# Norm weights by partition at rounding, more raw slots, one power per tile, and a split last gate in an eight-core encoder layer

**Profiler page.** One profiled execution on the slowest core, in us unless ns is written; L12 is line 12 of the kernel. 1 busy time (PEld: TensorE's weight loads), 2 busy tenths in 40 slices (PEclk: granted clock), 3 DMA queues, 4 the chain that ended last, 5 costly groups with the idle time before them and its releaser, 6 DMA issues.

```text
span 453.8 us, 6362 instructions; the slowest of 8 cores (449.0 to 453.8 us)
## 1 busy us (share of the span) xinstructions
PE 425.2 (94%) x2392; PEld 362.3 (80%) x2392; DVE 320.3 (71%) x422; ACT 257.4 (57%) x356; POOL 27.8 (6%) x60
## 2 busy tenths in 40 slices
PE   1999899999999999999999999998999999987893
PEld 0889677988888889879898899986788888866782
DVE  2737999988886553437524554488998998878894
ACT  3765776586853332324313243487589777666493
POOL 0029300000000000000000000010000000000000
PEclk9999999999999999999999999999999999999898
DMA  7999789999781010311003112899999999999921
GB/s 210 337 322 333 240 240 289 321 251 292 209 272 48 3 46 1 92 48 46 1 1 92 48 46 74 260 251 319 334 339 316 321 336 333 326 311 334 337 85 46
DMA packets 25805, 92.04 MB, mean 203 GB/s; under 512 B 2992, under 2 KB 3248, under 8 KB 25776
## 3 DMA queue, kind: packets, MB, share of 16 engines
q1 hardware_dynamic: 25776, 91.64, 64.0%
HBM read 91.11 MB, written 0.52 MB: 202 GB/s over the span
## 4 chain that ended last, share of the span: by engine, by line
PE 62%; DVE 5%; DMA 4%; issue 2%; ACT 1%; POOL 0%; POOLq 0%; ACTq 0%; DVEq 0%
PE banks L1130 55%; DMA w_raw<-in_stream_dram 4%; PE banks L1304 3%; PE banks L1153 3%; DVE w_lo L836 2%; PE banks L1282 1%; DVE v L879 1%; DVE probs L1016 1%; ACT w_hi L664 0%; DVE wt_lo L836 0%; DVE probs L955 0%; ACT v L696 0%; POOL shifted L600 0%; ACT y L828 0%; DVE o_nat L1037 0%
## 5 line engine op out<-in xcount | busy, mean ns | idle before, releaser
L836 DVE TENSOR_TENSOR w_lo<-w_raw,w_hi 128x1024 fp32r<-128x1024 f32 x148 | 175.1, 1219 | 23.6 <-ACT w_hi L664 23.1
L664 ACT CAST w_hi<-w_raw 128x1024 fp32r<-128x1024 f32 x148 | 150.0, 1051 | 33.2 <-DMA w_raw<-in_stream_dram 24.7
L1130 PE MATMUL banks<-w_hi,h_hi 128*128 128x256 f32 (+1 forms) x304 | 92.6, 305 | 0.6 <-ACT w_hi L664 0.3
L1130 PE MATMUL banks<-w_hi,h_lo 128*128 128x256 f32 (+1 forms) x304 | 91.2, 300 | 0.0
L1130 PE MATMUL banks<-w_lo,h_hi 128*128 128x256 f32 (+1 forms) x304 | 91.1, 300 | 0.0
L1130 PEld LDWEIGHTS banks<-w_hi,h_hi 128*128 128x128 f32 x304 | 58.1, 191 | 4.2 <-issue 2.5
L1130 PEld LDWEIGHTS banks<-w_hi,h_lo 128*128 128x128 f32 x304 | 58.1, 191 | 2.0
L1130 PEld LDWEIGHTS banks<-w_lo,h_hi 128*128 128x128 f32 x304 | 58.1, 191 | 1.6
L879 DVE SCALAR_TENSOR_TENSOR v<-banks,x_rstd,v 128x256 fp32r<-128x256 f32 x32 | 14.0, 478 | 38.4 <-ACT v L696 38.2
L696 ACT ACTIVATE v<-banks,x_rstd 128x256 fp32r<-128x256 f32 x32 | 13.4, 469 | 46.0 <-PE banks L1130 45.1
L1130 PE MATMUL banks<-h_hi,w_hi 128*128 128x512 f32 x96 | 38.0, 396 | 0.0
(11 more groups left out here) (211 smaller groups left out, 718.4 us busy)
## 6 DMA issues: line engine op xcount, KB each, us to landing
w_raw<-in_stream_dram SPq DMA_DIRECT2D x148, 512.0 KB, 11.8
xt_tile<-in_xt_dram SPq DMA_DIRECT2D x8, 512.0 KB, 11.7
x_tile<-in_x_dram SPq DMA_DIRECT2D x8, 512.0 KB, 14.3
gain_mix<-in_g_mix_dram SPq DMA_DIRECT2D x1, 512.0 KB, 17.5
gate_f<-in_b_branch_gate_dram SPq DMA_DIRECT2D x1, 512.0 KB, 18.6
distance<-const_distance_dram SPq DMA_DIRECT2D x1, 512.0 KB, 8.8
gate_a<-in_b_branch_gate_dram SPq DMA_DIRECT2D x1, 512.0 KB, 9.5
x_own<-in_x_dram SPq DMA_DIRECT2D x1, 512.0 KB, 3.5
```

The costliest lines, as they stand in the source:

```text
L664: nc.scalar.copy(w_hi_buf[at][:], w_raw[RAW_HOME[j][0]][:]).then_inc(w_hi, 1)
L836: return nc.vector.tensor_tensor(dst, src, hi.bitcast(F32), ALU.subtract)
L1130: ins = nc.tensor.matmul(out_ap, a, b, start=first and q == 0, stop=last and q == 2)
```

**Starting point.**

| what | value |
|---|---|
| time, median of 3 runs | 455.6 us (455.19 to 455.95) |
| time of the profiled execution | 455.61 us |
| its span, slowest core | 453.8 us |
| TensorE busy | 425.2 us (94%) |
| VectorE busy | 320.3 us (71%) |
| ScalarE busy | 257.4 us (57%) |
| GpSimd busy | 27.8 us (6%) |
| DMA queue of the kernel | 91.64 MB, 64.0% of 16 engines' span |

**Task.**

```python
h = rmsnorm(x, g_mix)
u = h @ w_in                                  # [fourier | q | k | v]
y_f = fourier_mix(u_f) @ w_fourier_out        # real part of a 2-D DFT, 8 groups of 128 channels
y_a = diff_attention(q, k, v, lam, slopes, g_subln, lam_init) @ w_attn_out   # 8 heads
gates = sigmoid(h @ w_branch_gate + b_branch_gate)
x = x + (gates[0] * y_f + gates[1] * y_a) @ w_o
h2 = rmsnorm(x, g_ffn)
x = x + (silu(h2 @ w_ffn_gate) * (h2 @ w_ffn_up)) @ w_ffn_down      # D_FF = 2816
h3 = rmsnorm(x, g_ple)
x = x + sigmoid(h3 @ w_ple_gate) * (p @ w_ple_proj)
return rmsnorm(x, g_final)
```

**Modification.**

- The weights of the norms `g_mix`, `g_ffn` and `g_ple` are no longer rows: they lie as columns in `cols`, and are applied after the transposes, where channels are partitions, by the rounding itself (`scaled_hi`, `scaled_lo`), in four instructions of 128 columns where one of 512 stood. The loads of three rows of 512 KB and the six multiplications of VectorE with them go; ScalarE copies the Fourier sums to `a_nat`.
- The freed space makes raw slots: one at 132 K from the scores of the last head but one, another at 136 K from the last scores, one at 4 K after the last values, and five more (160, 144, 168, 148, 152 K) around the last product of attention.
- GpSimd makes one power per token tile; VectorE makes the root by a reciprocal and the ratio.
- The last gate's second half is made in pieces of 384 and 128 columns, in banks of their own, and its sigmoid, products and sums of squares follow in pieces. ScalarE issues the store of the first half.
- The order of steps in the opening and in the pairs of heads is rewritten, and the limits on how far weights are rounded ahead (`HI_LIMIT`, `LO_LIMIT`) have more entries.

```diff
+LAST_PIECES = ((0, HALF, 2), (HALF, D - P, 3), (D - P, D, 6))
 OPENING = [
-    ("V", 0, 0), ("V", 0, 1), ("RT", 0), ("PS", 0), ("PS", 1), ("PS", 2), ("PS", 3), ("RT", 1), ("Q", 0, 0),
-    ("PS", 4), ("Q", 0, 1), ("AT", 0), ("Q", 1, 0), ("AT", 1), ("Q", 1, 1), ("U", 0, 0), ("U", 0, 1), ("U", 1, 0),
+    ("V", 0, 0), ("V", 0, 1), ("PS", 0), ("PS", 1), ("RT", 0), ("PS", 2), ("PS", 3), ("RT", 1), ("Q", 0, 0),
+    ("PS", 4), ("Q", 0, 1), ("Q", 1, 0), ("AT", 0), ("AT", 1), ("Q", 1, 1), ("U", 0, 0), ("U", 0, 1), ("U", 1, 0),
...
 RAW_POOL = [(88 + 4 * r, None, None, None) for r in range(RAW_SLOTS)]
-RAW_POOL += [(at, LAST_S, ("score_done", 2 * HEADS), None) for at in (184, 188)]
-RAW_POOL += [(at, LAST_V, ("v_done", 4 * PAIRS), None) for at in (8, 12, 16, 20)]
+RAW_POOL += [(132, ("S", HEADS - 2), ("score_done", 2 * HEADS - 2), None)]
+RAW_POOL += [(at, LAST_S, ("score_done", 2 * HEADS), None) for at in (136, 184, 188)]
+RAW_POOL += [(at, LAST_V, ("v_done", 4 * PAIRS), None) for at in (4, 8, 12, 16, 20)]
+RAW_POOL += [(160, ("T", HEADS - 1, 1), ("t_done", 2 * HEADS), ("PG", 0, 0))]
+RAW_POOL += [(at, ("PV", HEADS - 1), ("pv_done", HEADS), until) for at, until in
+             ((144, None), (168, None), (148, ("D", NJ - 1, 0)), (152, ("D", NJ - 1, 0)))]
...
                 sp.wait_ge(score_done, 2 * HEADS)
                 sp.dma_start(x_own[:], x[0]).then_inc(late_in, 16)
-                sp.dma_start(gain_ffn[:], g_ffn).then_inc(late_in, 16)
                 sp.dma_start(p_raw[:], p).then_inc(late_in, 16)
-                sp.dma_start(gain_ple[:], g_ple).then_inc(late_in, 16)
                 sp.dma_start(gain_final[:], g_final).then_inc(late_in, 16)
...
-            sp.dma_start(gain_mix[:], g_mix).then_inc(gain_in, 16)
...
-            for n, t in enumerate(X_ORDER):
+            for t in X_ORDER:
                 pool.wait_ge(x_sqd if t in SQUARES_DVE else x_sq, SQ_AT[t] + 1)
                 inverse_rms(x_rstd[:, t:t + 1], x_mean[:, t:t + 1], eps_col[:], x_inv)
-                if t >= HALVES:
-                    pool.wait_ge(x_inv, n + 1)
-                    nc.gpsimd.tensor_tensor(x_sign[:, t - HALVES:t - HALVES + 1], x_rstd[:, t:t + 1],
-                                            sign_in[:, t - HALVES:t - HALVES + 1], ALU.mult).then_inc(x_signs, 1)
-                else:
-                    nc.gpsimd.tensor_tensor(x_root[:, t:t + 1], shifted[:, n:n + 1], half_col[:], ALU.pow).then_inc(x_roots, 1)
-                    pool.wait_ge(x_signs, t + 1)
-                    pool.wait_ge(x_roots, t + 1)
-                    nc.gpsimd.tensor_tensor(x_ratio[:, t:t + 1], x_sign[:, t:t + 1], x_root[:, t:t + 1], ALU.mult)\
-                        .then_inc(x_ratios, 1)
...
+            def scaled_hi(dst, src, gains, done):
+                for f in range(4):
+                    ins = nc.scalar.activation(dst[:, f, :], src[:, f * P:(f + 1) * P], ACT.Copy, scale=gains[:, f:f + 1])
+                ins.then_inc(done, 1)
...
+            def scaled_lo(lo, src, gains, hi, done):
+                for f in range(4):
+                    ins = nc.vector.scalar_tensor_tensor(lo[:, f, :], src[:, f * P:(f + 1) * P], gains[:, f:f + 1],
+                                                         hi[:, f, :].bitcast(F32), ALU.mult, ALU.subtract)
+                ins.then_inc(done, 1)
...
             def comb(t):
+                dve.wait_ge(x_inv, X_ORDER.index(t) + 1)
+                nc.vector.reciprocal(x_root[:, t:t + 1], x_rstd[:, t:t + 1]).then_inc(x_roots, 1)
+                dve.wait_ge(x_roots, t + 1)
+                nc.vector.scalar_tensor_tensor(x_ratio[:, t:t + 1], x_root[:, t:t + 1], sign_in[:, t:t + 1],
+                                               x_rstd[:, HALVES + t:HALVES + t + 1], ALU.mult, ALU.mult).then_inc(x_ratios, 1)
                 dve.wait_ge(x_ratios, t + 1)
...
                     nc.vector.tensor_tensor(x1[:, half(c)], turn_bank(("O", c)), x_own[:, half(c)], ALU.add)\
                         .then_inc(turn_read, 1)
-                    dve.wait_ge(turn_read, TURN["O", c] + 1)
-
-                    nc.vector.tensor_tensor(xg[:, half(c)], x1[:, half(c)], gain_ffn[:, half(c)], ALU.mult)\
-                        .then_inc(xg_done, 1)
...
+            def last_columns(s):
+                for lo, hi, at in LAST_PIECES[1:]:
+                    cols_of = slice(lo - HALF, hi - HALF)
+                    for q in range(COUNT[s]):
+                        w_his, w_los = chunk(FIRST[s] + q, HALF)
+                        for i in range(2):
+                            k = 2 * (COUNT[s] * s[2] + q) + i
+                            ins = passes(bank(at, 0, hi - lo), x2t_hi[:, k, :], x2t_lo[:, k, :], w_his[:, i, cols_of],
+                                         w_los[:, i, cols_of], k == 0, k == KT - 1)
+                        if hi == D:
+                            ins.then_inc(chunk_done, 1)
+                    if hi != D and s[2] == 1:
+                        ins.then_inc(gate_done, 1)
```

More of the change, by code:

```diff
@@ L110 @@
 OPENING = [
[2 rows of a table removed]
[2 rows of a table added]
     ("QT", 0), ("U", 1, 1), ("QT", 1), ("UT", 0), ("V", 0, 2), ("UT", 1), ("G", 0, 0), ("G", 0, 1), ("G", 1, 0),
     ("CH", 0), ("G", 1, 1), ("F", 0, 0), ("F", 0, 1), ("S", 0), ("V", 0, 3), ("F", 1, 0), ("F", 1, 1),
+]
+FIRST_PAIR = [
+    ("T", 0, 0), ("S", 1), ("G", 2, 0), ("T", 0, 1), ("G", 2, 1), ("K", 2, 0), ("T", 1, 0), ("PV", 0), ("OS", 0),
+    ("K", 2, 1), ("T", 1, 1), ("K", 3, 0), ("ON", 0), ("S", 2), ("PV", 1), ("OS", 1), ("K", 3, 1), ("ON", 1),
+]
+PAIR = [
+    ("T", 0, 0), ("V", 0, 0), ("S", 1), ("T", 0, 1), ("V", 0, 1), ("V", 0, 2), ("V", 0, 3), ("K", 2, 0), ("PV", 0),
+    ("T", 1, 0), ("OS", 0), ("K", 2, 1), ("ON", 0), ("T", 1, 1), ("K", 3, 0), ("S", 2), ("PV", 1), ("OS", 1),
+    ("ON", 1), ("K", 3, 1),
 ]
@@ L135, in schedule @@
     out = FIRST_KEYS + OPENING
[L136 to L139, removed]
-        else:
[L141 to L144, removed]
+    out += FIRST_PAIR
+    for p in range(1, PAIRS - 1):
+        out += [(kind, p if kind == "V" else 2 * p + n, *part) for kind, n, *part in PAIR]
     out += LATE
@@ L170 @@
 HI_LIMIT = {
-    ("QT", 0): 3, ("UT", 0): 6, ("UT", 1): 2, ("G", 1, 0): 5, ("F", 1, 0): 5, ("T", 6, 1): 6, ("V", 3, 3): 6,
-    ("A", 0, 1): 6, ("G", 3, 0): 3, ("A", 1, 1): 6, ("O", 0, 3): 5, ("O", 1, 3): 5, ("FU", 0, 1): 4,
[4 rows of a table added]
 }
 LO_LIMIT = {
[3 rows of a table removed]
[4 rows of a table added]
 }
 EARLY_VALUES = (("V", 0, 0), ("V", 0, 1))
-KEY_HIGHS = ("Q", 0, 0)
+SUMS_COPIED = ("Q", 0, 1)
+KEY_HIGHS = ("Q", 1, 0)
 KEY_LOWS = ("U", 1, 0)
@@ L293, in tiles, with encoder_layer @@
     return ap.rearrange("p (f c) -> p f c", c=P)
-def encoder_layer(nc, x, xt, p, stream, cols_in, consts_in, g_mix, b_branch_gate, g_ffn, g_ple, g_final,
+def encoder_layer(nc, x, xt, p, stream, cols_in, consts_in, b_branch_gate, g_final,
                   chan_in, pos_in, distance_in, out):
@@ L377, in column @@
             return place(name, used[0] - 32 * (-(-n // 8)), [P, n])
-        x_mean, x_rstd, x_sign = column("x_mean", TT), column("x_rstd", TT), column("x_sign", HALVES)
+        x_mean, x_rstd = column("x_mean", TT), column("x_rstd", TT)
         x_ratio, slots, slot_part = column("x_ratio", HALVES), column("slots", 2 * GROUPS), column("slot_part", GROUPS)
-        cols = column("cols", KT + HEADS + HALVES + 2)
+        cols = column("cols", KT + HEADS + HALVES + 2 + 2 * KT)
         gain_col, q_scale = cols[:, 0:KT], cols[:, KT:KT + HEADS]
@@ L384, in encoder_layer @@
         single = cols[:, KT + HEADS + HALVES + 1:KT + HEADS + HALVES + 2]
+        ffn_col, ple_col = (cols[:, KT + HEADS + HALVES + 2 + KT * n:KT + HEADS + HALVES + 2 + KT * (n + 1)] for n in range(2))
+        gain_of = {"x1T": ffn_col, "x2T": ple_col}
         row_max, neg_max, exp_sum = column("row_max", 16), column("neg_max", 16), column("exp_sum", 16)
@@ L421, in encoder_layer @@
         x3 = place("x3", 164 * K, [P, D])
-        junk = place("junk", 168 * K, [P, D])
+        junk = place("junk", 176 * K, [P, D])
         x3g = place("x3g", 172 * K, [P, D])
@@ L495, in encoder_layer @@
         signal = {"k_done": k_done, "v_done": v_done, "a_done": a_done, "chunk_done": chunk_done,
-                  "score_done": score_done}
+                  "score_done": score_done, "t_done": t_done, "pv_done": pv_done}
         gates = (gate_f, gate_a)
@@ L587, in _ @@
                     load_bias(0, gate_f)
-            for n in range(2):
-                sp.wait_ge(y_done[n], 1)
-                sp.dma_start(out[:, half(n)], y[:, half(n)]).then_inc(out_stored, 16)
+            sp.wait_ge(y_done[1], 1)
+            sp.dma_start(out[:, half(1)], y[:, half(1)]).then_inc(out_stored, 16)
             sp.wait_ge(out_stored, 32)
@@ L639, in _ @@
             pool.wait_ge(r_sq, 3)
-            nc.gpsimd.tensor_tensor(r_sum[:], r_mean[:, 2:3], eps_col[:], ALU.add).then_inc(r_summed, 1)
```

(88 more changed lines are left out.)

29 lines of the change are left out of this document (11 added, 18 removed), and 11 rows, old and new, of tables (HI_LIMIT, LO_LIMIT).

**Forecast.** The prediction took TensorE as the bound nearly everywhere (busy 425.2 of 453.8 us), and the weight stream late in the feed-forward part. Its sum was 455.6 - 4.8 - 1.6 - 0.3, or 448.9 us, range 445.5 to 453.0.

**After the run.** The edit saved 1.4% of the run time.

The changed kernel took 449.49 us (median of 4 runs, 448.82 to 452.41) against 455.77 us before (4 runs): a ratio of 0.9861, with a 95% interval of 0.9819 to 0.9903. The forecast was 448.9 us. One run of 452.41 us apart, the runs lie within 1.2 us. Each kernel of the experiments was timed beside the kernel before on one chip, where that took a median of 454.0, 456.2 or 455.7 us; a ratio is to the kernel before on the same chip, and leaves out the runs in which the cores of a die showed a lower granted clock and took some per cent longer.

A forecast was written before the change was run, and what follows sets the result against it.

The forecast's parts named there:

- The late stand: Late feed-forward part: TensorE's 3.6 us wait for a low part goes; 5.5 us on the slowest core, counted as 4.8 us.
- the slow matmuls: Right after that feed-forward wait: 12 matmuls take 4.61 us where 24 take 5.46 us; the 1.9 us lost goes.
- The wait for the reciprocal roots: Opening: TensorE's 1.6 us wait for GpSimd on every core goes with half the powers and transposes two steps later.
- The rounding in four pieces: Rounding after the transposes: the multiplications that go pay for the four pieces; zero net.
- The tail: Last gate and after: narrower final operations save 1.3 us, twice as many matmuls cost 1.0 us; net 0.3 us saved.

**Why the prediction was right in its sum, and where its steps were not.**

The main cause of the measured 6.3 us (455.77 to 449.49 us) is the raw slots that open early: some 1.2 MB more weights are in SBUF before the transfers fill up, and the slowest core stands less for a weight chunk in the feed-forward part. With the raw slots of before put back into the changed kernel it took 451.74 us, 0.9952 of the time before instead of 0.9861; with only the three early slots left of the eight new ones it took 0.9866. By these ratios the slots carry some 0.9 of the 1.4 per cent. It is no difference between chips: on the chip where the kernel with the slots of before took 451.74 us, two others with all the new slots took 447.61 us (the last gate whole) and 448.91 us (two powers on GpSimd).

**The late stand, forecast at -4.8 us, measured -4.5 us: the stand went, but half of the reason and the way to the size were wrong.** I said that TensorE's stand for `gt_lo`, the low part of the operand of the down product, and the slow matmuls behind it would go. Both went. The stand fell from 3.2 to 0.4 us on the mean of the cores. The slow matmuls were a matter of the clock: late in the stand or right behind it the granted clock fell to 0.50, the lower of its two levels (1.2 GHz), for 3.4 us on six of the eight cores, and after the change it was 1.00 in this stretch on all eight. A window on core 0 before, and one behind the stand that is left on core 2 after; the third number from the end is the granted clock:

```profile
422.20:425.60 3.40, 3.40 (x10) 2.54 (x9) 2.86 (x4) 1.52 (x2) 0.00 (x0) 0.50 0.97 357
418.20:423.60 5.40, 5.40 (x25) 4.32 (x24) 4.02 (x5) 2.27 (x3) 0.00 (x0) 1.00 1.01 335
```

At half the clock 3.4 us lose 1.7 us, on six of eight cores 1.3 us on the mean. The stretch from the first matmul on `x1T` to the last of the down product fell by 4.5 us, from 98.3 to 93.8 us, and stand and clock together make 4.1 us of that. My 4.8 us was the distance of the slowest core from the fastest, as if the change would only level them. It did not level them: the fastest core had stood 2.7 us too and went from 449.0 to 443.4 us, the slowest from 453.8 to 447.9 us, and the distance after is 4.5 us. That 4.8 us came near the 4.5 us of the stretch is luck.

My reason was two loads of 512 KB going and slots opening earlier. The loads are worth nothing in the time: with the slots of before, the kernel took 451.74 us without them and 451.75 us with them back. They had run where the DMA engines were 83% busy, and the slots were what kept more weights out. Leaving them out helped the slowest core only because their space became slots. Nor is it the number of slots: the five that open at the last product of attention, put into the kernel before, gave 0.9984, an interval that holds 1, because from there on the engines are 99% busy. The slot that opens at the scores of the last head but one took the rate of the 24 us before the last scores from 23 to 45 GB/s, one chunk; the others that open by the last values gave the rest.

The slots show less on the mean of the cores than in the time. In one profile of each kernel the stand was 3.2 us before, 2.1 us in the changed kernel with the slots and loads of before, 1.2 us with the slots of before alone, and 0.4 us after; the clock fell with it on six cores, two, one and none; the stretch took 98.3, 96.3, 95.0 and 93.8 us. The last step, that of the slots, is 1.2 us of the 4.5 us on the mean, but it takes the longest stand and the fall of the clock from the core that ended last, which spent 98.8 us in this stretch with the slots of before and 96.2 us after. The first step, 2.0 us, stays open: such a stretch differs by about 1 us from profile to profile, the 0.7 us that TensorE came later to it gave the transfers time, and the kernel before was itself 1.8 us faster on the chip of the two middle kernels.

**The wait for the reciprocal roots, forecast at -1.6 us: about right in size, but not by the power.** I said that TensorE waits 1.6 us for GpSimd on every core, and that half the powers and the transposes two steps later would end it. Before, the wait stood on six of the eight cores, 1.2 to 3.5 us, 1.7 us on the mean of the eight; on the three cores where it was 2.2, 3.4 and 3.5 us the granted clock fell to 0.50 for 3.4 to 6.8 us in the wait or right behind it, which I had not priced. One of these three, core 2:

```profile
46.70:53.50 6.80, 5.44 (x15) 4.51 (x16) 6.02 (x12) 3.98 (x8) 3.25 (x6) 0.50 0.95 323
```

After, both are gone on every core, and the opening fell by 2.0 us, in a stretch that varies by some 1 us. With the second power back on GpSimd and the rest of the new opening kept, no wait of more than 0.2 us for it came back, and the kernel took 0.9892, which the runs do not tell apart from 0.9861. So the power was not needed; that the order of the steps did it is the likeliest reading, but no run put the old order back.

**The pairs of heads, not in the sum: -1.4 us.** Between the first and the last scores every core became 1.3 or 1.4 us faster. The list of waits before had three waits of TensorE for the low part of the attention weights, 1.3 us in all:

```profile
PE banks L1153 <- DVE wt_lo L836: 1.3, 3, 0.5
```

After the change they are not there. I read that list and left the row out of the sum, though the diff moved just these steps. No run took this order out alone.

**The rounding in four pieces, forecast at zero: +1.3 us.** The way to the first matmul on `x1T` is 0.7 us longer and that to the first on `x2T` 0.6 us. I set the multiplications that go against the pieces that come, as if TensorE waited for both. A multiplication took 0.70 us of VectorE, but most of it ran while TensorE had matmuls to do: before, TensorE waited 0.2 us for it (`xg`) ahead of `x1T`, and not at all ahead of `x2T`. For the pieces it does wait, 0.8 us for the low part of `x1T`. The two waits, the first before and the second after the change:

```profile
PE banks L1153 <- DVE xg L1086: 0.2, 1, 0.2
PE banks L1149 <- DVE x1t_lo L853: 0.8, 1, 0.8
```

Four instructions of 128 columns, each with the scaling by a column in it, took 1.14 us on ScalarE where one of 512 had taken 0.59, and 1.12 us on VectorE where one had taken 0.68. Before, at the first half of `x2T`:

```profile
431.94 0.59 ACT L802 CAST x2t_hi<-banks 128x512 fp32r<-128x512 f32 x1 [3.63 <-PE banks L1153]
...
432.83 0.68 DVE L836 TENSOR_TENSOR x2t_lo<-banks,x2t_hi 128x512 fp32r<-128x512 f32 x1
```

and after, on the slowest core:

```profile
424.25 1.14 ACT L670 ACTIVATE x2t_hi<-banks,cols 128x128 fp32r<-128x128 f32 x4 [3.70 <-PE banks L1187]
...
425.43 1.12 DVE L853 SCALAR_TENSOR_TENSOR x2t_lo<-banks,cols,x2t_hi 128x128 fp32r<-128x128 f32 x4 [0.92 <-ACT x2t_hi L670]
```

TensorE needs both, one after the other, which is 0.99 us more, of which matmuls still at hand cover a part, and the signal that lets the next engine go comes only with the fourth piece. At `x2T` VectorE then comes later to the weight chunk behind it, and TensorE waits 0.4 us for that (the same core):

```profile
427.83 0.47 PE L1149 MATMUL banks<-w_hi,x2t_hi 128*128 128x512 f32 x1 [0.41 <-DVE w_lo L849]
```

This is read from the rows; no run put the single instructions back.

**The tail, forecast at -0.3 us: +1.1 us.** The last gate grew by 1.6 us and the tail behind it fell by 0.5. I forecast 1.3 us less from three operations behind the last matmul on 128 columns and not 512, and 1.0 us more from twice as many matmuls. At three quarters of 0.70 us each, the three would save 1.6 us and not 1.3; but a piece of VectorE on 128 columns took 0.28 us, not a quarter of 0.70. Of the matmuls, a piece of 128 columns took 0.11 us from start to start, not a quarter of the 0.23 us of 512. With the last gate whole the kernel took 0.9860 against 0.9861, so the time shows nothing for the split. And I took the last piece for the end of the chain. It was the first half: the swap of two waits put a table load of 1.28 us between the first half's product and its sigmoid, and VectorE was still at the longer pieces when the short one was ready. With the waits back in order the tail fell from 7.8 to 7.0 us. The Trainium skill, ScalarE: Activation LUTs, section What ACT_TABLE_LOAD costs, gives 1283 ns for the load and 1380 ns of drain with it. The load agrees; no such drain stands in this trace, where the sigmoid begins 0.02 us behind the load and, with the waits back in order, the load 0.03 us behind the rounding ahead of it.

By the stretches the change is worth 5.5 us on the mean of the cores, against a forecast of 6.7 us; the time, that of the slowest core, fell by 6.3 us and came out within 0.6 us of the forecast. The unforecast 1.4 us in the pairs and 0.4 us more in the opening paid for most of the 2.7 us by which the rounding and the tail were mis-sized. That the sum came so close is in good part luck; right was that the late stand, its largest term, and the slow matmuls behind it would go.

**What to carry to other kernels.**

A prefetch slot is worth what the transfers can do at the moment it opens: look at the DMA share of that stretch, and count the bytes that are in before the share reaches 1. A load taken out of a stretch that still had room gave nothing to the time here. A wait cost more than its length here: look at the granted clock in it and behind it. When an instruction is cut into pieces, price each piece from rows of the same width, and follow the chain of every piece to the end: the last one is not always the one that ends it, and a table load can move behind a wait when two waits change places.

**What the runs showed that I had not expected.**

Four operations of 128 columns, with a scaling by a column added, cost almost twice one of 512 without it: 1.14 against 0.59 us on ScalarE, 1.12 against 0.68 us on VectorE. A matmul of 128 columns with a weight load of its own starts 0.11 us after the one before it, one of 384 columns 0.17 us, one of 512 columns 0.23 us, at a granted clock of 1.00. The Trainium skill, TensorE: Matmul & The Clock Gate, section Back-to-back issue gap, says that in a stream of such pairs both the weight load and the matmul set the spacing, and gives 81 ns for 128 columns and 131 ns for 512. The trend is the same; the measured spacings of these float32r matmuls are longer, and they decide here.
